# Two gate tiles of the mixing projection and two gated levels, run inside the cached attention

### What does this kernel compute?

```python
qm, km, vm, qg, kg, vg, gg, rg = jnp.split(h @ w_mix_in, MIX_SPLITS, axis=-1)   # 3*512, 2*256, 2*512, 16 columns
...
o_moba = moba_fn(qm, km, vm)            # prompt: causal; sample: paged cache of 8 x 2048 rows, top 3 blocks
o_gla, s_fin = gla_chunked(qg, kg, vg, log_a, gla_s0, gla_chunk)
# gla_output:
o = o * lax.rsqrt(jnp.mean(jnp.square(o), axis=-1, keepdims=True) + RMS_EPS) * norm_g
return (o.astype(dtype) * jax.nn.silu(gg.reshape(B, S, GLA_HEADS, GLA_DV))).reshape(B, S, D_GLA)
# decoder_layer:
mix = jnp.concatenate([o_moba, o_gla], axis=-1) @ w_mix_out
```

### What does the change do?

The projection has 10 tiles instead of 12. The two gate tiles come as two "page" groups into ring slots among the K and V pages. Each is multiplied as two halves of 128 columns: ScalarE rounds a half into `gg_high`, VectorE writes its remainder into `ring_low`, TensorE makes the 24 products, and the sigmoid is 0.5 tanh(v/2) + 0.5. Halves 0 and 1 stand at points 7 and 8, halves 2 and 3 behind the key turns of pair 2. Levels 4 and 5 move to points 1 and 3; the GLA values are turned after the last tile. Since `Hh` and `Hl` are still needed for the gate, the prompt's output and the first pair's heads are first kept in `M` and split into `Hh`, `Hl` at point 13. The buffers for the first pages change with it.

```diff
-MI_TILES = [0, 1, 2, 3, 6, 7, 4, 5, 8, 9, 10, 11]
+MI_TILES = [0, 1, 2, 3, 6, 7, 4, 5, 8, 9]
+GG_TILE = 10
...
+LEVEL_AT = {1: 4, 3: 5}
+GG_AT = {7: 0, 8: 1}
+GG_BY = {(1, 1): 2, (1, 2): 3}
+GG_FOR = (4, 3)
+RESTORE_AT = 13
...
-        PAGE_GROUPS += [("k", 1, 3, bi) for bi in range(2)] + [("v", 0, 2, 0), ("v", 0, 3, 0)]
+        PAGE_GROUPS += [("k", 1, 3, bi) for bi in range(2)] + [("v", 0, 2, 0), ("v", 0, 3, 0), ("g", 0, 0, 0)]
...
-        PAGE_GROUPS += [("v", _i, _j, 0)]
+        PAGE_GROUPS += ([("g", 1, 0, 0)] if (_i, _j) == (1, 1) else []) + [("v", _i, _j, 0)]
...
-    queue, last, buf, before = [(RING_AT[MI] + x) % R for x in range(R)] + [IN_C, IN_H, IN_P], {}, [], []
+    queue, last, buf, before = [(RING_AT[MO - R] + x) % R for x in range(R)] + [IN_C, IN_P, IN_E], {}, [], []
...
             # load_pages, SyncE
+                if kind == "g":
+                    c = 256 * (GG_TILE + i)
+                    for j in range(4):
+                        sp.dma_start(raw[:, b, 512 * j:512 * j + 512].rearrange("p (k f) -> p k f", k=2),
+                                     mix_in[:, 2 * j:2 * j + 2, c:c + 256]).then_inc(page_landed[b], 16)
+                    return
...
             # TensorE
+            def gg_half(h):
+
+                bank = turn_bank(("gg", h))
+                low = gg_part(ring_low, h)
+                pe.wait_ge(gg_hi, h + 1)
+                for k in range(KT):
+                    pe.matmul(bank[:, 0:N], gg_high[:, k, :], Hh[:, k, :], start=(k == 0), stop=False)
+                    pe.matmul(bank[:, 0:N], gg_high[:, k, :], Hl[:, k, :], start=False, stop=False)
+                pe.wait_ge(gg_lo, h + 1)
+                for k in range(KT):
+                    m = pe.matmul(bank[:, 0:N], low[:, k, :], Hh[:, k, :], start=False, stop=(k == KT - 1))
+                m.then_inc(tp_filled, 1)
...
-                if n == 10:
-                    pe.wait_ge(out_read, READ["MI"] + 10)
-                    turn_back("nvg", CVG)
...
-            pe.wait_ge(out_read, READ["MI"] + 12)
+            pe.wait_ge(out_read, READ["MI"] + NMI)
+            turn_back("nvg", CVG)
             turn_keys(0, 0, 0)
             turn_keys(0, 0, 1)
             def point(x):
+                if x in LEVEL_AT:
+                    level(LEVEL_AT[x])
+                if x in GG_AT:
+                    gg_half(GG_AT[x])
                 if x in AT_POINT:
                     mix(AT_POINT[x])
...
+                    if (i, j) in GG_BY:
+                        gg_half(GG_BY[i, j])
                     values(i, 0, j)
...
             # ScalarE
+            def kept_high():
+
+                act.wait_ge(tp_act, act_through(FILL_AT[("po", HP - 1)]))
+                for x in range(2):
+                    act_(Hh[:, 2 * x:2 * x + 2, 0:S], kept_rows(x).rearrange("p (c n) -> p c n", c=2)
+                         ).then_inc(kept_hi, 1)
+                act_(Hh[:, 0:HP, S:S + 2 * T], kept_heads()).then_inc(kept_hi, 1)
+
+            def gg_round(h):
+
+                if h % 2 == 0:
+                    n = GROUP_AT[("g", h // 2, 0, 0)]
+                    act.wait_ge(page_landed[BUF[n]], 64 * TURN_IN[n])
+                if h:
+                    wait_fill(("gg", h - 1))
+                else:
+                    act.wait_ge(stored, 4 * 16)
+                act_(gg_high[:, :, :], gg_part(raw, h)).then_inc(gg_hi, 1)
+
+            def gg_exps(h):
+
+                wait_fill(("gg", h))
+                act_(M[:, CGG + h, :], tb(("gg", h))[:, 0:N], ACT.Tanh, scale=0.5).then_inc(gg_exp, 1)
...
-                    for h in range(2):
-                        act_(M[:, c + h, :], B[b0 + h][:, 0:N], ACT.Sigmoid).then_inc(mi_sig, 1)
...
             # ScalarE, point(x)
+                if x in GG_AT:
+                    gg_exps(GG_AT[x])
+                    if GG_AT[x] % 2 == 0:
+                        gg_round(GG_AT[x] + 1)
+                if x == RESTORE_AT:
+                    kept_high()
...
             # VectorE
+            def gg_rest(h):
+
+                dve.wait_ge(gg_hi, h + 1)
+                dve.tensor_tensor(gg_part(ring_low, h), gg_part(raw, h), f32(gg_high[:, :, :]), ALU.subtract
+                                  ).then_inc(gg_lo, 1)
+
+            def gg_gate(h):
+
+                v = M[:, CGG + h, :]
+                dve.wait_ge(gg_exp, h + 1)
+                step(dve.tensor_scalar(v, v, 0.5, 0.5, ALU.mult, ALU.add))
+                dve.tensor_tensor(v, v, tb(("gg", h))[:, 0:N], ALU.mult).then_inc(tp_dve, 1)
...
                 choose(i)
+                if i == 1:
+                    gg_rest(0)
                 point(m0)
```

More of the change, by code:

```diff
@@ L70 @@
 R = 4
-A1, F1, O1, A2, MI, MO, A3, F2, O2, END = 0, 8, 52, 68, 74, 86, 90, 94, 116, 132
+A1, F1, O1, A2, MI, MO, A3, F2, O2, END = 0, 8, 52, 68, 74, 84, 88, 92, 114, 130
+NMI = MO - MI
 BARE = (F1 + 2, F1 + 3, F1 + 6, F1 + 7)
-MI_TILES = [0, 1, 2, 3, 6, 7, 4, 5, 8, 9, 10, 11]
+MI_TILES = [0, 1, 2, 3, 6, 7, 4, 5, 8, 9]
+GG_TILE = 10
 EARLY_SLOT = (2, 1)
@@ L82 @@
 CLOSING = (1, 1, KT - 1)
-READ = {"F1": 1, "O1": 23, "MI": 31, "MO": 43, "F2": 47, "O2": 69}
+READ = {"F1": 1, "O1": 23, "MI": 31, "MO": 41, "F2": 45, "O2": 67}
 RING_ORDER = (list(range(A1, A1 + 5)) + [F1] + list(range(A1 + 5, A1 + 8))
@@ L162, in mix_fills @@
         fills += [("ps", 2 * k), ("ps", 2 * k + 1)]
[L163 to L166, removed]
     if k in (13, 14):
@@ L175, in mix_fills, with level_fills @@
     return fills
+def level_fills(lv):
+    return [("ga", lv, 0), ("ga", lv, 1)] + ([("ga2", 0), ("ga2", 1)] if lv == 0 else [])
 def key_fills(i, j):
@@ L183 @@
 PAGE_GROUPS = [("k", 0, j, bi) for j in range(4) for bi in range(2)]
-GAPS = [[] for _ in range(12)]
+GAPS = [[] for _ in range(NMI)]
 GAPS[0] = [("rg",)]
@@ L189 @@
 GAPS[5] = [("nk", t) for t in range(3)]
-for _lv in range(6):
-    GAPS[6 + _lv] += mix_fills(7 + _lv)
+for _lv in range(4):
+    GAPS[6 + _lv] += level_fills(_lv)
 GAPS[8] += [("nv", t) for t in range(3)]
-GAPS[10] += [("nvg", t) for t in range(3)]
 FILLS = [key for gap in GAPS for key in gap]
@@ L196 @@
 AT_POINT = {x: x - 4 for x in range(4, 11)} | {x: x + 1 for x in range(11, 19)}
-def point_fills(x):
-    return mix_fills(AT_POINT[x]) if x in AT_POINT and AT_POINT[x] != 12 else []
-FILLS += key_fills(0, 0) + key_fills(0, 1) + point_fills(0) + key_fills(0, 2) + point_fills(1) + [("own", 0)]
+LEVEL_AT = {1: 4, 3: 5}
[3 more added lines that the diff above has]
+RESTORE_AT = 13
+def point_fills(x):
+    fills = level_fills(LEVEL_AT[x]) if x in LEVEL_AT else []
+    if x in GG_AT:
+        fills += [("gg", GG_AT[x])]
+    return fills + (mix_fills(AT_POINT[x]) if x in AT_POINT else [])
+FILLS += [("nvg", t) for t in range(3)] + key_fills(0, 0) + key_fills(0, 1) + point_fills(0) + key_fills(0, 2) + point_fills(1) + [("own", 0)]
 FILLS += key_fills(0, 3) + point_fills(2)
@@ L225 @@
             FILLS += ([("own", _i + 1)] if _j == 3 else []) + key_fills(_i + 1, _j)
+        if (_i, _j) in GG_BY:
+            FILLS += [("gg", GG_BY[_i, _j])]
         FILLS += point_fills(_m + 2 + _j) if _j < 2 else []
-        PAGE_GROUPS += [("v", _i, _j, 0)]
+        PAGE_GROUPS += ([("g", 1, 0, 0)] if (_i, _j) == (1, 1) else []) + [("v", _i, _j, 0)]
 PAGE_GROUPS += [("v", NPAIR - 1, g, 1) for g in range(4)]
@@ L231 @@
 FILL_AT = {key: n for n, key in enumerate(FILLS)}
-IN_RING, IN_H, IN_M, IN_W, IN_C, IN_P = range(GROUPS), GROUPS, GROUPS + 1, GROUPS + 2, GROUPS + 3, GROUPS + 4
-BEGIN_AT = {GROUP_AT[("v", 1, 1, 0)]: IN_M, GROUP_AT[("v", 2, 2, 0)]: IN_W}
+IN_RING, IN_H, IN_M, IN_W, IN_C, IN_P, IN_E = (range(GROUPS), GROUPS, GROUPS + 1, GROUPS + 2, GROUPS + 3, GROUPS + 4,
+                                                 GROUPS + 5)
+BEGIN_AT = {GROUP_AT[("v", 1, 1, 0)]: IN_M, GROUP_AT[("v", 1, 2, 1)]: IN_H, GROUP_AT[("v", 2, 2, 0)]: IN_W}
 LAST_IN = {IN_H: GROUP_AT[("v", 2, 3, 0)], IN_M: GROUP_AT[("k", 3, 3, 1)], IN_W: GROUP_AT[("v", 3, 0, 0)],
-           IN_P: GROUPS + 2}
+           IN_P: GROUPS + 2, IN_E: GROUP_AT[("v", 1, 3, 0)]}
 def place_groups():
-    queue, last, buf, before = [(RING_AT[MI] + x) % R for x in range(R)] + [IN_C, IN_H, IN_P], {}, [], []
+    queue, last, buf, before = [(RING_AT[MO - R] + x) % R for x in range(R)] + [IN_C, IN_P, IN_E], {}, [], []
+    late = {}
     for n in range(len(PAGE_GROUPS)):
@@ L244, in place_groups @@
         queue = [b for b in queue if n <= LAST_IN.get(b, n)]
-        b = queue.pop(0)
-        queue.append(b)
+        b = queue.pop(next(x for x, b in enumerate(queue) if b in IN_RING or PAGE_GROUPS[n][0] != "g"))
+        if PAGE_GROUPS[n][0] == "g":
+            late[n + GG_FOR[PAGE_GROUPS[n][1]]] = b
+        else:
+            queue.append(b)
+        if n in late:
+            queue.append(late.pop(n))
         buf.append(b)
@@ L272, in on_act @@
         return key[1] == 5
-    return key[0] in ("rg", "nk", "nv", "nvg", "pt", "kd", "sp")
+    return key[0] in ("rg", "nk", "nv", "nvg", "pt", "po", "kd", "sp") or key == ("pick", 0)
```

(164 more changed lines are left out.)

### Where does the old version spend its time?

The page is one execution under the profiler, slowest core; times in us unless marked ns, Lnnn a source line. Parts: engine busy times, 40 slices in busy tenths (PEclk is TensorE's granted clock), DMA queues, the critical chain, the costliest instruction groups (busy, mean ns, idle before and its releaser), DMA issues. The chain is left out here.

```text
span 885.1 us, 17068 instructions
## 1 busy us (share of the span) xinstructions
PE 841.2 (95%) x6877; PEld 749.4 (85%) x6877; DVE 543.1 (61%) x850; ACT 350.1 (40%) x501; POOL 27.7 (3%) x32
## 2 busy tenths in 40 slices
PE   5999999999999999999998999899999999999994
PEld 2599989989999599998666777689699999999993
DVE  1565464455665789685686564536876766555556
ACT  2432232333433445445556444443533333334341
POOL 0000000000000000000000000002000000000002
PEclk9999999999999999999999999999999999999997
DMA  9995979988846544536998999999565556535421
GB/s 318 326 282 181 267 231 282 250 243 233 259 137 220 193 144 143 173 126 223 384 335 316 388 385 358 324 378 301 157 182 158 160 155 191 161 99 164 132 66 59
DMA packets 208004, 200.96 MB, mean 227 GB/s; under 512 B 9601, under 2 KB 161293, under 8 KB 207798
## 3 DMA queue, kind: packets, MB, share of 16 engines
q1 hardware_dynamic: 206532, 196.04, 70.2%
q0 software_dynamic: 704, 2.49, 0.8%
q10 hardware_dynamic: 690, 1.35, 0.5%
HBM read 196.04 MB, written 3.80 MB: 226 GB/s over the span
## 5 line engine op out<-in xcount | busy, mean ns | idle before, releaser
L837 PE MATMUL B<-Hh,wh 128*128 128x320 f32 x864 | 257.7, 312 | 0.0
L838 PE MATMUL B<-Hl,wh 128*128 128x320 f32 x864 | 255.0, 309 | 0.0
L1917 DVE TENSOR_TENSOR wl<-raw,wh 128x2048 fp32r<-128x2048 f32 x90 | 206.6, 2297 | 78.9 <-ACT wh L1524 78.7
L1524 ACT ACTIVATE wh<-raw 128x2048 fp32r<-128x2048 f32 x90 | 172.0, 1912 | 127.4 <-PE B L842 92.0
L837 PEld LDWEIGHTS B<-Hh,wh 128*128 128x128 f32 x864 | 162.2, 188 | 7.3 <-DVE hf L2108 5.0
L838 PEld LDWEIGHTS B<-Hl,wh 128*128 128x128 f32 x864 | 162.3, 188 | 0.3
L842 PE MATMUL B<-Hh,wl 128*128 128x320 f32 x864 | 144.2, 309 | 0.0
L842 PEld LDWEIGHTS B<-Hh,wl 128*128 128x128 f32 x864 | 131.2, 188 | 0.0
L837 PE MATMUL B<-Gh,wh 128*128 128x320 f32 x352 | 104.4, 310 | 0.0
L838 PE MATMUL B<-Gl,wh 128*128 128x320 f32 x352 | 103.7, 308 | 0.0
L1524 ACT ACTIVATE sg<-B 128x320 f32<-128x320 f32 x46 | 20.1, 437 | 195.2 <-PE B L842 185.3
(11 more groups left out here) (303 smaller groups left out, 917.1 us busy)
## 6 DMA issues: line engine op xcount, KB each, us to landing
raw<-in_w_ffn_in SPq DMA_DIRECT2D x88, 512.0 KB, 6.8
raw<-in_w_ada SPq DMA_DIRECT2D x60, 512.0 KB, 5.6
ring<-in_cache_k SPq DMA_DIRECT2D x88, 256.0 KB, 5.1
ring<-in_cache_v SPq DMA_DIRECT2D x76, 256.0 KB, 5.1
raw<-in_w_ffn_out SPq DMA_DIRECT2D x32, 384.0 KB, 3.4
raw<-in_w_mix_in SPq DMA_DIRECT2D x24, 512.0 KB, 4.8
raw<-in_w_ffn_out SPq DMA_DIRECT2D x32, 320.0 KB, 4.1
M<-in_cache_v SPq DMA_DIRECT2D x18, 256.0 KB, 5.3
```

The source lines that it names most:

```text
L837: pe.matmul(out, w, xh[k], start=start and k == 0, stop=False)
L838: pe.matmul(out, w, xl[k], start=False, stop=False)
L1524: return act.activation(out, in_, func, **kw)
L1917: dve.tensor_tensor(dst, raw_view(n), f32(wh[:, wbuf(n), :]), ALU.subtract).then_inc(lo_ready, 1)
```

### How long did it take before?

| | before |
| --- | --- |
| device time, median of 3 | 887.79 us (886.62 to 889.43) |
| the profiled execution | 886.85 us, span 885.1 us |
| TensorE matmul busy | 841.2 us (95%) |
| VectorE busy | 543.1 us (61%) |
| ScalarE busy | 350.1 us (40%) |
| HBM read, rate over the span | 196.04 MB, 226 GB/s |
| DMA share, GB/s in the slice from 443 to 465 us | 0.9, 335 |

### What was predicted before the run?

TensorE was taken to set the time where the change acts; 1.0 + 1.8 + 1 + 1 = 4.8 us gained, less 1.5 of new waits, made 3.3 us faster: 884.5 us, range 878.5 to 890.5.

### Did it help?

Slower: a run takes 1.0% more time than it did.

The changed kernel takes 896.5 us (median of 4, 894.94 to 897.72) against 887.2 us of the kernel before on the same chip: a ratio of 1.0101, interval 1.0083 to 1.0119. It is 9.3 us slower, outside the range. The profiled execution took 896.9 us with a span of 895.1 us, 10.0 us more than before.

A forecast was written before the change was run, and what follows sets the result against it.

The forecast's parts named there:

- TensorE's work stays as it was, so only filled holes count: Projection and attention: TensorE sets the time and its products only move, so the gain is only the idle time they fill.
- 14.4, 1.5 and a wait of 1.0: End of projection: two tiles of 14.4 us and two levels of some 1.5 leave; a 1.02 us wait counts as filled.
- New waits at four halves, two late levels and the kept copies: Attention: waits that the moved gate work, the levels and the `kept` copies add, 1.5 us in all.
- Holes filled: TensorE's idle time filled by moved products: 1.0 + 1.8 + 1, and 1 us of the lower clock, 4.8 us.
- The wait of 1.02 us at the end of the projection: Ahead of the first key turn, behind the second gate tile: a hole counted as filled, 1.0 us of gain.
- the 3.3 us in the softmax chain of pair 1: Attention: a hole moved more than filled, as exponentials queue behind half 0's tanh and a rounding; 1 of 3.3 us counted.
- The 1.8 us that were taken for late pages: Attention near 465 us: part of 4.0 us that key turns wait for "kT", partly late pages; counted as 1.8 us gain.
- The other side as the prediction named it: Attention: halves stall TensorE some 2.5 us each, softmax chain shifts, 10 us against 4.8: 893 us; slower had chance 0.21.
- The gate's 2 MB cost DMA 5.4 us, which the longer stage covers: Attention: loading the gate weights takes DMA 5.4 us at 387 GB/s, hidden by the longer stage.

### Why was the prediction wrong?

The main cause of the slowdown: TensorE waits for the gate's halves (four, each half a gate tile, 24 products), because ScalarE and VectorE take up a half's rounding, tanh and multiply only behind other work that these steps do not need. With those three steps put ahead of that work, and nothing else changed, the kernel took 886.77 us instead of 896.5, level with the 888.12 us of the kernel before that ran beside it (ratio 0.9989, 0.9966 to 1.0012). Putting half 0 alone earlier gave 891.39 us, 5.1 of the 9.7 us. Not all of the 9.3 us is this: of the 10.0 us between the two profiled executions 6.4 stand behind the start of the kernel and 3.6 in it.

- **TensorE's work stays as it was, so only filled holes count.** This held. The two tiles and two levels left the projection: counted from the first FFN product behind the start, the first key turn came 16.6 us earlier, where 14.4, 1.5 and a wait of 1.0 had been counted. With the new waits taken away, the moved work cost about what it had cost in the projection, and the time was that of before.
- **New waits at four halves, two late levels and the kept copies: 1.5 us.** This is the step that failed. At half 0 TensorE waited 5.12 us for the rounding, at half 2 for 1.29 us, and key turns waited 1.79 and 1.57 us for the multiplies of halves 2 and 3: 9.8 us. Half 0 then took 5.24 us instead of 3.61, at the lower clock, 1.6 us more. The rounding itself lasts 1.05 us; what was left out of the sum is what stands ahead of it. ScalarE had it behind an eviction that waited 5.57 us for VectorE's maxima, and these stood behind a softmax. Of the late levels and the kept copies one wait of 0.43 us shows, ahead of a level. The Trainium skill states in PSUM — Partial Sum Buffer, Engine vs sequencer instructions, that the queues of ScalarE and VectorE are strictly first in, first out. The trace agrees: the rounding began at 464.50 us, in the tail of the eviction of 464.01.
- **Holes filled: 4.8 us.** Right in part, and not where it was counted. The wait of 1.02 us at the end of the projection went. Of the 3.3 us in the softmax chain of pair 1 only 1 had been counted, and all of it went: TensorE waited there four times between 474 and 489 us, 3.8 us in all, and none of these waits is left, with the order mended either. One of them, 1.46 us, was for the remainder of the prompt's output, which the change takes at a later point; so that part was removed more than filled. The 1.8 us that were taken for late pages stayed: TensorE was busy 8.18 us in that stretch both before and after. Of the 4.0 us of waits for copied keys in which they had been placed only 0.27 stand there, and the largest, 2.55 us, stands at 564 us. In that stretch TensorE waits 1.55 us in both kernels for VectorE's eviction of the own scores (`arow`); in the changed kernel the last of the pages turned next had been asked for 14 us earlier. That was no hole that more time for DMA could fill. The granted clock of that stretch was 0.83 before and 1.00 after, with the same wait; whether the change did that is not shown.
- **The other side as the prediction named it.** It had each half stall TensorE some 2.5 us for its rounding and remainder and the softmax chain shift, 893 us. The mechanism is the one that happened, 9.8 us in four waits, with a clock that fell on top. That 4 times 2.5 comes so near is luck: half 0 alone waited 5.12 us, half 1 not at all, two waits were for multiplies, and no wait was left in the softmax chain. It was given as the unlikely way, though the order of the two queues stood in the code, and ScalarE's waits for VectorE's maxima in the trace of before (47.6 us in 14 waits from 411 to 592 us).
- **The gate's 2 MB cost DMA 5.4 us, which the longer stage covers.** Nothing speaks against it: with 1/16 of them loaded the kernel took 896.37 us, with the same four waits of 5.12, 1.29, 1.79 and 1.57 us.
- **What the traces do not settle.** The 3.6 us at the start go with a granted clock of 0.61 from 20 to 30 us, and 1.00 in the kernel before. Another trace with the same work at the start, of the kernel with 1/16 of the gate loaded, shows 1.00 too, and its first FFN product is still 1.15 us later than before. How often the clock falls there in either kernel was not tried, so the share of the start in the 9.3 us between the medians stays open. The order's part does not hang on it alone: among executions of one mean granted clock, 0.983, the changed kernel took 896.90 us, the kernel before 891.04 and 891.18, and the kernel with the order mended 892.50 and 890.38. That is 4.4 to 6.5 us for the order, where the medians have 9.7.

### What carries over to other kernels?

When work moves between stages, cost each helper step (rounding, eviction, activation) by what stands ahead of it in its engine's order, and by what that waits for, not by its duration: here 1.05 us of rounding made a wait of 5.12. Put a step whose inputs are long there ahead of one that waits for a neighbour, and check that the bank or buffer it frees is not wanted meanwhile. On a stage where TensorE is busy nearly all the time, moving its work gains at most the idle time that goes with it: with the order mended the gain here was 1.4 us, which does not clear the noise. Before a hole is counted as filled, read what ended the wait in it.

### What did the runs show of the hardware?

The granted clock fell behind holes of TensorE, and not always to the same degree: behind a wait of 5.12 us the products of half 0 followed each other at 0.27 us, the lower level (1.2 GHz), until 469 us, and the stretch from 460 to 470 us had a granted clock of 0.83. In the run with 1/16 of the gate loaded, behind the same wait, it was 0.66; with half 0 rounded earlier and without the wait, 1.00, with 0.15 us a product. Behind a wait of 1.55 us it was 0.83 in the kernel before and 1.00 in the changed one. The Trainium skill's TensorE: Matmul & The Clock Gate, What's actually happening, has two levels for that clock, 1.2 and 2.4 GHz; the two distances between products, 0.27 and 0.15 us, agree with it, though their ratio is 1.8 and not 2.
